# Reordering the second block of a two-block fp32 transformer: projection pieces inside the attention heads

**Trace summary.** The page is one execution under the profiler, slowest core; times in us unless marked ns, Lnnn a source line. Parts: engine busy times, 40 slices in busy tenths (PEclk is TensorE's granted clock), DMA queues, the critical chain, the costliest instruction groups (busy, mean ns, idle before and its releaser), DMA issues.

```text
span 1170.5 us, 13235 instructions
## 1 busy us (share of the span) xinstructions
PE 1087.8 (93%) x4954; PEld 852.2 (73%) x4954; DVE 542.3 (46%) x872; ACT 422.7 (36%) x789; POOL 271.7 (23%) x256
## 2 busy tenths in 40 slices
PE   4999989799797889999999999998998999999997
PEld 3745776575556779888878888878777677778786
DVE  4474666935959552222233333444398331112523
ACT  6301543322144552232332232344344333243632
POOL 5060003524826021121110000010332322062001
PEclk8999999898899989999999999999998898687999
DMA  9210221211100612333323223331122211010111
GB/s 307 79 33 4 72 84 61 70 39 36 36 19 1 208 44 73 85 96 108 92 87 108 94 86 108 103 118 48 55 82 73 81 64 64 1 64 4 69 36 73
DMA packets 68103, 86.75 MB, mean 74 GB/s; under 512 B 4466, under 2 KB 48100, under 8 KB 67981
## 3 DMA queue, kind: packets, MB, share of 16 engines
q1 hardware_dynamic: 68045, 85.98, 23.1%
HBM read 83.87 MB, written 2.10 MB: 73 GB/s over the span
## 4 chain that ended last, share of the span: by engine, by line
PE 77%; DVE 13%; ACT 4%; issue 3%; POOL 2%; DMA 1%; SPq 0%; POOLq 0%; DVEq 0%; ACTq 0%
PE bank L644 20%; PE bank L645 20%; PE bank L646 20%; PE bank L1060 3%; PE bank L797 3%; PE bank L1084 3%; PE bank L845 2%; PE bank L1073 2%; DVE weight_low L487 2%; DVE main L1998 1%; DVE top L1997 1%; ACT weight_high L1166 1%; PE bank L745 1%; DVE main L2015 1%; PE bank L1063 1%
## 5 line engine op out<-in xcount | busy, mean ns | idle before, releaser
L1166 ACT ACTIVATE weight_high<-raw_weights 128x1024 fp32r<-128x1024 f32 (+2 forms) x118 | 117.5, 999 | 353.6 <-PE bank L646 346.4
L487 DVE TENSOR_TENSOR weight_low<-raw_weights,weight_high 128x1024 fp32r<-128x1024 f32 (+1 forms) x84 | 109.0, 1301 | 252.8 <-ACT weight_high L1166 252.7
L644 PE MATMUL bank<-x_high,weight_high 128*128 128x512 f32 (+1 forms) x544 | 211.8, 389 | 11.1 <-DVE weight_low L487 10.4
L645 PE MATMUL bank<-x_low,weight_high 128*128 128x512 f32 (+1 forms) x544 | 209.3, 385 | 0.0
L646 PE MATMUL bank<-x_high,weight_low 128*128 128x512 f32 (+1 forms) x544 | 208.7, 384 | 0.0
L644 PE MATMUL bank<-weight_high,x_high 128*128 128x512 f32 (+2 forms) x496 | 190.5, 384 | 16.1 <-DVE weight_low L487 7.6
L646 PE MATMUL bank<-weight_high,x_low 128*128 128x512 f32 (+2 forms) x496 | 188.8, 381 | 0.0
L645 PE MATMUL bank<-weight_low,x_high 128*128 128x512 f32 (+2 forms) x496 | 188.6, 380 | 0.0
L644 PEld LDWEIGHTS bank<-x_high,weight_high 128*128 128x128 f32 x544 | 105.6, 194 | 35.2 <-DVE weight_low L487 13.0
L646 PEld LDWEIGHTS bank<-x_high,weight_low 128*128 128x128 f32 x544 | 105.5, 194 | 19.8
L645 PEld LDWEIGHTS bank<-x_low,weight_high 128*128 128x128 f32 x544 | 105.5, 194 | 19.3 <-issue 0.5
(11 more groups left out here) (282 smaller groups left out, 1633.6 us busy)
## 6 DMA issues: line engine op xcount, KB each, us to landing
raw_weights<-in_w_in SPq DMA_DIRECT2D x32, 512.0 KB, 4.7
raw_weights<-in_w_mlp_in SPq DMA_DIRECT2D x32, 512.0 KB, 5.2
raw_weights<-in_w_mlp_out SPq DMA_DIRECT2D x32, 512.0 KB, 4.3
raw_weights<-in_w_in SPq DMA_DIRECT2D x28, 384.0 KB, 3.8
raw_weights<-in_w_out SPq DMA_DIRECT2D x16, 512.0 KB, 4.6
x<-in_x SPq DMA_DIRECT2D x8, 512.0 KB, 6.1
out<-main SPq DMA_DIRECT2D x4, 512.0 KB, 2.6
raw_weights<-in_w_in SPq DMA_DIRECT2D x4, 390.0 KB, 4.3
```

The lines of the kernel that those rows point to most:

```text
L487: eng.tensor_tensor(lo, src, hi.bitcast(F32), ALU.subtract).then_inc(split_ready, 1)
L644: pe.matmul(o, lh, rh, start=start, stop=False)
L645: pe.matmul(o, lh, rl, start=False, stop=False)
L1166: ac.activation(hi, src, ACT.Copy).then_inc(high_ready, 1)
```

**Timings so far.**

| what | before |
|---|---|
| time, median of 3 | 1162.89 us (1156.06 to 1163.07) |
| span of the profiled execution (no other time of it is given) | 1170.5 us |
| TensorE busy | 1087.8 us (93%) |
| VectorE busy | 542.3 us (46%) |
| ScalarE busy | 422.7 us (36%) |
| GpSimd busy | 271.7 us (23%) |
| granted TensorE clock, mean | 0.948 |

**Reference program.**

```python
h = rmsnorm(x, norm_g[layer])
z = jnp.einsum('bld,dc->blc', h, w_in[layer])
(pv, pg, dq, dk, dv, dg, iq, ik, iw, fq, fk, fv, fg, ff) = split_columns(z)
a_out = pool_mixer(pv, pool_w[layer], pool_scale[layer]) * jax.nn.silu(pg)
b_o = dsa_mixer(dq, dk, dv, iq, ik, iw * idx_w_scale, topk)     # 6 heads of 64, topk 128
b_out = b_o.reshape(B, L, DSA_WIDTH) * jax.nn.silu(dg)
log_f = jax.nn.log_sigmoid(ff + fox_bf[layer])
c_o = fox_mixer(fq, fk, fv, log_f)                              # 6 heads of 64, causal
c_out = c_o.reshape(B, L, FOX_WIDTH) * jax.nn.silu(fg)
mixed = jnp.concatenate([a_out, b_out, c_out], axis=-1)
x = x + jnp.einsum('blc,cd->bld', mixed, w_out[layer])
return rmsnorm(x, final_g)
```

**Patch.** The forget gates' six columns move from the group fg to the group index (read there as rows 64 to 69 of one tile), so their turn by TensorE falls away. Group fg moves behind dv. The index dots stand in fours behind the pieces 1 to 6 of the twelve pieces of fq, fk and fv, and the choosing of keys is spread anew. Each of the twelve heads has two pieces of a projection beside it: scores, a piece, the turning of the head before, a piece, the values of the head before (one head late, where it was two). Of the PSUM banks, four hold the projections' tiles from the index group's end on, and the small tiles go round in the other four. The end is reordered: mT 3, 4, 5, the last head's turning, the pool tiles, then the parts of fin0 in another order of channels. GpSimd gates the "f" heads before the pool windows.

```diff
...
@@ -84,10 +87,10 @@
         "out1": ("w_out", 512, 512, tok("mx01", 0, 512)),
-        "index": ("w_in_2", OFF_IQ, 296, many("iq", IH * ID) + [(("ik", 0), "ch", 256, ID + IH)]),
+        "index": ("w_in_2", OFF_IQ, IX_COLS + AH, many("iq", IH * ID) + [(("ik", 0), "ch", 256, FF_ROW + AH)]),
         "fq": ("w_in_2", OFF_FQ, AW, many("fq", AW)),
         "fk": ("w_in_2", OFF_FK, AW, many("fk", AW)),
-        "fg": ("w_in_2", OFF_FG, AW + AH, tok("fg", 0, AW + AH)),
+        "fg": ("w_in_2", OFF_FG, AW, tok("fg", 0, AW)),
         "fv": ("w_in_2", OFF_FV, AW, tok("fv", 0, AW)),
@@ -100,11 +103,11 @@
 GROUPS = weight_groups()
-GROUP_ORDER = ["hv", "hx1", "hx2", "mq", "mk", "mv", "mo", "out0", "out1", "index", "fq", "fk", "fg", "fv",
-               "dq", "dk", "dv", "pool", "dg", "fin0", "fin1"]
-K_ORDER = {"out0": (4, 5, 6, 7, 0, 1, 2, 3), "fin0": (0, 1, 6, 7, 2, 5, 3, 4)}
+GROUP_ORDER = ["hv", "hx1", "hx2", "mq", "mk", "mv", "mo", "out0", "out1", "index", "fq", "fk", "fv",
+               "dq", "dk", "dv", "fg", "pool", "dg", "fin0", "fin1"]
+K_ORDER = {"out0": (4, 5, 6, 7, 0, 1, 2, 3), "fin0": (5, 6, 0, 7, 1, 2, 3, 4)}
 N_BEFORE = 9
@@ -114,10 +117,17 @@
 HEADS = [("f", h) for h in range(AH)] + [("d", h) for h in range(AH)]
-LAG = 2
-BETWEEN = {0: "dq", 1: "dk", 2: "dv", 5: "pool", 8: "dg"}
-CHOICE_TILE, CHOICE_HEAD = [16, 30, 40], [43, 46, 48]
+BESIDE_HEADS = ["dq", "dk", "dv", "fg", "pool", "dg"]
+INDEX_PIECES = ["fq", "fk", "fv"]
+DOTS_AFTER = {1 + n: (1 + n // 2, 4 * (n % 2)) for n in range(6)}
+CHOICE_DOTS = {1: (0, 2), 2: (2, 4), 3: (4, 6), 4: (6, 7), 5: (7, 24)}
+CHOICE_HEAD = {0: (24, 32), 1: (32, 40), 2: (40, 48)}
 def psum_order():
@@ -150,21 +160,23 @@
     o += [("ff1", f) for f in range(NFF)] + [("ff2", n) for n in range(2 * NT)]
-    o += norm(2) + group("index") + group("fq") + [("iw", 0)]
-    for i, g in enumerate(("fk", "fg", None), 1):
-        o += [("ix", i, h) for h in range(IH)] + (group(g) if g else [])
-    o += [("ff", 0)] + group("fv")
+    o += norm(2) + group("index")
+    for n in range(4 * len(INDEX_PIECES)):
+        if n % 4 == 0:
+            o += group(INDEX_PIECES[n // 4])
+        if n == 0:
+            o += [("iw", 0)]
+        if n in DOTS_AFTER:
+            i, h0 = DOTS_AFTER[n]
+            o += [("ix", i, h) for h in range(h0, h0 + 4)]
     for n, (kind, h) in enumerate(HEADS):
         o += scores_of(kind, h)
-        if n >= LAG:
-            o += values_of(*HEADS[n - LAG])
-        if n in BETWEEN:
-            o += group(BETWEEN[n])
-    o += [("mix_pool", j) for j in range(PW // P)] + [("mT", j) for j in (3, 4, 5)] + group("fin0")
-    o += [("mT", j) for j in (0, 1)]
-    for head in HEADS[-LAG:]:
-        o += values_of(*head)
-    o += [("mT", 2)] + group("fin1")
+        if n % 2 == 0:
+            o += group(BESIDE_HEADS[n // 2])
+        if n:
+            o += turned_of(*HEADS[n - 1]) + [values_of(*HEADS[n - 1])]
+    o += [("mT", j) for j in (3, 4, 5)] + turned_of(*HEADS[-1]) + [("mix_pool", j) for j in range(PW // P)]
+    o += group("fin0") + [values_of(*HEADS[-1])] + [("mT", j) for j in range(3)] + group("fin1")
     return o
@@ -172,21 +184,32 @@
     return ([("nF", h)] if kind == "f" else []) + [(kind + "s", h, i) for i in range(NT)]
+def turned_of(kind, h):
+    return [(kind + "T", h, i) for i in range(NT)]
 def values_of(kind, h):
-    return [(kind + "T", h, i) for i in range(NT)] + [(kind + "o", h)]
+    return (kind + "o", h)
 def bank_table():
...
     table, tiles_in = {}, [0] * 8
-    last = order.index(GROUPS["fin0"][3][0][0])
-    held = [n % 8 for n in range(last, last + NT)]
-    others = [b for b in range(8) if b not in held]
+    last = order.index(("iq", 0))
+    wide = {name: n for g in INDEX_PIECES + BESIDE_HEADS + ["fin0"] for n, (name, *_) in enumerate(GROUPS[g][3])}
+    small = 0
     for n, name in enumerate(order):
-        b = n % 8 if n < last + NT else others[n % 4]
+        if n < last:
+            b = n % 8
+        elif name in wide:
+            b = (last + 4 + wide[name]) % 8
+        else:
+            b = (last + small % 4) % 8
+            small += 1
         table[name] = (b, tiles_in[b])
...
@@ -1019,30 +1045,30 @@
             project_renewed(2, lambda *args: project_first("index", *args), [name for name, *_ in GROUPS["index"][3]])
-            project("fq")
-            for n in (("iq", 0), ("iq", 1), ("ik", 0)):
-                taken(pe, n)
-            o = tile(("iw", 0))
-            own = slice(ID, ID + IH)
-            for t in range(NT):
-                mm = pe.transpose(o[:, t * IH:(t + 1) * IH], iw_T[:, t * P:(t + 1) * P], ident[own, own])
-            made(mm, ("iw", 0))
-            for i, g in enumerate(("fk", "fg", None), 1):
-                for h in range(IH):
+            def turn_index_weights():
+                for n in (("iq", 0), ("iq", 1), ("ik", 0)):
+                    taken(pe, n)
+                o = tile(("iw", 0))
+                own = slice(ID, ID + IH)
+                for t in range(NT):
+                    mm = pe.transpose(o[:, t * IH:(t + 1) * IH], iw_T[:, t * P:(t + 1) * P], ident[own, own])
+                made(mm, ("iw", 0))
+            def dots(i, h0):
+                for h in range(h0, h0 + 4):
                     o = tile(("ix", i, h))
...
                                    ikT[r:r + ID, 0:(i + 1) * P], start=True, stop=True), ("ix", i, h))
-                if g:
-                    project(g)
-            o = tile(("ff", 0))
-            for t in range(NT):
-                taken(pe, ("fg", t))
-                mm = pe.transpose(o[0:AH, t * P:(t + 1) * P], fgate_tok[:, t, :], ident)
-            made(mm, ("ff", 0))
-            project("fv")
+            for n in range(4 * len(INDEX_PIECES)):
+                project(INDEX_PIECES[n // 4], [n % 4])
+                if n == 0:
+                    turn_index_weights()
+                if n in DOTS_AFTER:
+                    dots(*DOTS_AFTER[n])
             def scores(kind, h):
...
@@ -1073,6 +1101,11 @@
                     at0 += i + 1
+            def values(n):
+                kind, h = HEADS[n]
+                pt = probT[n % 2]
                 if h == 0:
@@ -1088,12 +1121,15 @@
                 scores(kind, h)
-                if n >= LAG:
-                    values(n - LAG, *HEADS[n - LAG])
-                if n in BETWEEN:
-                    project(BETWEEN[n])
-            pe.wait_ge(ld_pool, 16 * 4)
-            for j in range(PW // P):
+                project(BESIDE_HEADS[n // 2], [2 * n % 4])
+                if n:
+                    turn_probs(n - 1)
+                project(BESIDE_HEADS[n // 2], [2 * n % 4 + 1])
+                if n:
+                    values(n - 1)
+            def mix_pool(j):
                 pe.wait_ge(win_ready, j + 1)
@@ -1107,17 +1143,19 @@
                 turn_heads(j)
+            turn_probs(len(HEADS) - 1)
+            pe.wait_ge(ld_pool, 16 * 4)
+            for j in range(PW // P):
+                mix_pool(j)
             project_part("fin0", 0)
+            values(len(HEADS) - 1)
             turn_heads(0)
+            project_part("fin0", 1)
             turn_heads(1)
-            for n in range(len(HEADS) - LAG, len(HEADS)):
-                values(n, *HEADS[n])
-            project_part("fin0", 1)
+            project_part("fin0", 2)
             turn_heads(2)
-            project_part("fin0", 2)
             project_part("fin0", 3)
...
@@ -1439,10 +1477,11 @@
                 ac.activation(ikT[r * ID:(r + 1) * ID, :], o[0:ID, :], ACT.Copy)
-            free(ac.activation(iw_T, o[ID:ID + IH, :], ACT.Copy, scale=IH ** -0.5), name)
-            def relus(i):
-                for h in range(IH):
+            ac.activation(iw_T, o[ID:ID + IH, :], ACT.Copy, scale=IH ** -0.5)
+            free(ac.activation(f_f, o[FF_ROW:FF_ROW + AH, :], ACT.Copy), name)
+            def relus(i, h0):
+                for h in range(h0, h0 + 4):
                     n = (i - 1) * IH + h
...
@@ -1474,25 +1511,16 @@
                     free(i, name)
-            highs("fq", 2, 3)
-            highs("fk", 0, 1)
-            take("fq")
-            relus(1)
-            highs("fk", 2, 3)
-            highs("fg", 0, 1)
-            take("fk")
-            relus(2)
-            highs("fg", 2, 3)
-            highs("fv", 0, 1)
-            take("fg")
-            relus(3)
-            ac.wait_ge(fgate_abs, 1)
-            done(ac.activation(f_a, f_a, ACT.Exp, scale=-1.0))
-            ac.activation(f_a, f_a, ACT.Ln, bias=one_col[0:AH, :]).then_inc(fsoft_ready, 1)
-            highs("fv", 2, 3)
-            highs("dq", 0, 1)
-            take("fv")
+            for n in range(4 * len(INDEX_PIECES)):
+                high(PIECE["fq"] + n + 2)
+                if n == 0:
+                    ac.wait_ge(fgate_abs, 1)
+                    done(ac.activation(f_a, f_a, ACT.Exp, scale=-1.0))
+                    ac.activation(f_a, f_a, ACT.Ln, bias=one_col[0:AH, :]).then_inc(fsoft_ready, 1)
```

(131 more changed lines are left out.)

**Outcome.** Run time went down by 1.3%.

| kernel | median us | ratio to the kernel before | 95% interval |
|---|---|---|---|
| before | 1161.45 (1156.06 to 1163.07) | | |
| changed | 1146.30 (1143.69 to 1149.23) | 0.9869 | 0.9827 to 0.9912 |
| changed, timed again later (before: 1159.63) | 1145.61 | 0.9887 | 0.9861 to 0.9914 |

The change makes the kernel 1.1 to 1.3% faster, 13 to 15 us (0.9 to 1.7% by the wider of the two intervals). The profiled execution spans 1147.0 us; TensorE is busy 1070.6 us (93%) and the mean granted clock is 0.959, where it was 0.948.

What follows compares the result with a forecast made beforehand. TensorE was taken to bound the second block, so gain had to come from waits and clock: 6 + (33 - 12) + 2 for small waits - 3 of new costs = 26 us less, 1137 us, range 1115 to 1156.

Steps and rivals of the forecast that it cites:

- The clock: Second block's heads: of 33 us lost to low granted clock, 12 stay at six forget heads, 21 come back.
- The waits: TensorE waits: about 6 us back where index dots sit behind VectorE's choosing, 2 for small waits, 3 of costs against them.
- The new costs: Bank reuse waiting for ScalarE's copies, scores tied to VectorE's outputs by four small banks, crowded end: 3 us together.
- The way to the other side: Twelve heads: VectorE and ScalarE late for small banks, clock stays low; 36 us waits against 8 saved, 1191 us; slower 0.06.

**Why the prediction was right in its direction and its range, and too large in its size.**

What was forecast: 26 us less, 1137 us in a range of 1115 to 1156. Measured were 1146.3 us against 1161.45, 15 us less, and 14 us less when both were timed again. The change had the two sources of gain that were forecast, waits of TensorE and its granted clock. Their sizes came out otherwise: the clock gave far less than was expected, and the largest part that a run isolates is the index stage (the dots in fours between projection pieces, with the forget gates made early). The kernel before with this stage alone took 0.9932 of its time, 7.9 us less (4 to 12 by the interval), about half of the measured gain.

- **The clock (forecast 21 us, measured 6).** This is the term that was mis-sized. The forecast took 33 us of lost clock in six stretches of the kernel before and let 12 of them stay, 2 us at each of six forget heads ("f" heads). In the timed runs the lost clock (span x (1 - clock)) went from 52.0 to 46.3 us. Two errors are in the 21. First, the 33 us were read from one execution, of 1170.5 us and mean clock 0.948, which lost 61 us in all; the timed runs of the same kernel lose 52.0 on average. The kernel with the new index stage alone has the old order of the heads, and its trace lost 24 us in them, where the trace of before lost 32; so most of these 9 us seem to have stood in the heads of that one execution. Second, an f head cost more than 2 us: the two traces of the changed kernel lose 22.2 and 17.0 us from 880 to 1000 us, 3.7 and 2.8 us for each of the six. The forecast's own row had said so, 0.83 over 20 us with one f head in it, which is 3.4 us. The d heads (the other six) kept full clock as forecast. 33 - 9 - 17 to 22 leaves 2 to 7 us, and 6 were measured. The clock of the untouched first block differs by up to 5 us between traces, so the 6 is rough.
- **The waits (forecast 5 us net, measured 8 at full clock).** At full clock (span times mean clock, means of the timed runs) the kernel went from 1105.6 to 1097.3 us. The kernel before let the last eight index dots stand behind VectorE's choosing of keys, and ScalarE's work for the forget gates behind the dots, with one wait of TensorE of 5.6 us for the next weight piece. In the changed kernel that wait is gone, as forecast; with the new index stage alone 2.9 us of it stay. What the forecast had not counted is that the 24 dots themselves get shorter, 5.6 us of TensorE's busy time instead of 9.7. With the new index stage alone the kernel gains 4.9 us at full clock and 2.6 us of lost clock.
- **What the heads and the rest add.** From the kernel with the new index stage alone (0.9932) to the changed kernel (0.9887) there are 5 us, and the two intervals meet. They belong to the new order of the heads together with the group fg behind dv, the split of the banks beyond the index stage, and the new end of the block; no run takes these apart.
- **Why an f head costs so much.** Only f heads spread a row of 6 by 512 and add four causal masks with a 128-column product each; their scores take 5.1 us at full clock (875.58 to 880.72 us in the run with whole groups beside every second head), where those of a d head take 2.35. With the masks left out in all six and the row in four the kernel took 1125.4 us: 9 us of work and 11 us of lost clock less. The two heads that kept the row and lacked the masks had full clock in its trace. Moving the row alone to another place in the head, with no work left out, made no difference to the time (1144.8 us).
- **The parts need each other.** The changed kernel with its dots in runs of eight took 1165.2 us, 0.6% more than the kernel before: eight dots on four banks wait for the relus (6.1 us) and the clock falls behind them. The new index stage with the forget gates left behind the group fg took 1176.8 us, because the running sum came late, at 908.7 us, and 16 rounds of choosing stood behind it.
- **The new costs (forecast 3 us).** The first pieces of groups wait 2.3 us for ScalarE's copies in the index stage. In the end of the block TensorE waits 2.0 us for VectorE to read the turned heads and stands 1.5 us more at 1112 us, while 3.4 us of small waits in the heads and the end of the kernel before are gone. The size was about right, with 5.8 us of new waits and 3.4 us of old ones gone.
- **The way to the other side (forecast 1191 us, not met).** Late engines at the small banks, with pauses that keep the clock low, did not come. Pauses with low clock came from another side when the two pieces of each head were put together beside every second head: TensorE waits 23.5 us for the copies of the probabilities, loses 99.1 us of clock, and the kernel takes 1213.3 us.

The range of 1115 to 1156 us was wide enough to hold the error in the clock: with 6 us of clock and the forecast's own 5 us of waits the time would be 1152 us.

On the clock, the Trainium skill (TensorE: Matmul & The Clock Gate, section "What's actually happening") says that the gate is set by how busy TensorE has been. The trace agrees only in part: in the changed kernel the engine counts as busy 20.00 of 20.00 us from 920 to 940 us and is granted 0.76. In the d heads it is as busy and has 1.00. The same page of the Trainium skill advises against idle gaps (section "HAM oscillation — how this bites in real kernels"). The falls at the f heads come without any; the run with 23.5 us of waits has low clock around them, but it also puts the thin products closer together, so it doesn't show that the gaps are the cause.

What stays open: whether the masks make the clock fall or the time that row and masks take together; and what the 5 us beyond the index stage come from, whose interval reaches to zero.

**What to carry to other kernels.**

Read the lost clock from the mean clock of several timed runs, not from the one profiled execution, before it goes into a sum: here the one trace showed 9 us more than the average. When chains of several engines are to be hidden behind projection pieces, cut both sides small, and bring short results that many things wait for (here a running sum of gates) ahead of long ones in the engine's order; a half of such a change can be slower than nothing. A stretch of thin products can cost as much in clock as in its own time (here the row and the masks take 2.8 us of a head, 5.1 less 2.35, and 2.8 to 3.7 us of lost clock go with them), so leaving such products out (a mask folded into the bias that another engine adds anyway) may be worth more than reordering around them; this was not tried here with the full result.

**What the runs showed of the hardware.**

- TensorE's clock fell to half (1.2 of 2.4 GHz) at all six f heads of the changed kernel, in both of its traces, while the profile counted the engine busy without a gap, and at none of the six d heads. In the first trace stretches of 5 us inside three of the f heads show 0.50, the other three 0.54 to 0.66. The fall ran on into the dense piece (full products of 128 rows) behind it: after head 3's scores ended at 938.87 us, the stretch 940 to 945 us still shows 0.73, and 945 to 950 shows 1.00.
- With the causal masks left out, the two f heads that still spread their row show 1.00 in all stretches of 10 us from 870 to 900 us (one trace).
- The same kernel's clock differs between executions. The kernel with the index stage and gates alone ran from 1142.5 us at a mean clock of 0.967 to 1158.9 us at 0.953, the changed kernel from 1143.7 us at 0.962 to 1149.2 us at 0.957. In nine traces the first 795 us, whose work is the same in all, lost 22 to 27 us of clock.
